# Decoder step with sparse attention: short matmuls of neighbouring requests issued side by side on the PE array

## The diff under test

Five edits, all of order and place; no arithmetic is changed.

1. Prompt index scores are issued in pairs (even and odd head), each pair waits for both relus of the pair before, and each `token_chunk` is cut in two (3 and 2 token tiles) so that one part follows each pair.
2. Sample index dots are issued for requests 2i and 2i+1 together, for both halves in a row, at the start of every second request.
3. Sample keys are turned and copied by halves of a pair of requests, and the logits of a pair and a half are issued with the two requests alternating. `sample_logits(i, hf)` now stands ahead of `turn_keys(i + 1, hf)`.
4. Sample values are issued page by page over four requests.
5. Places and loads follow: keys 5 move from `x0` to `spare1` and are loaded by SP right behind keys 4, keys 6 are loaded early into `x0`, keys 7 early by POOL into `r0`; values 4 and 5 wait for two turned requests, values 6 and 7 for six. Two of the 14 late pick rounds move ahead of the mLSTM normalisation on DVE.

```diff
+PICKS_NORM = 2
...
-        K_PLACE = (cq0, cq1, first0, first1, spare0, x0, cq0, first0)
-        V_PLACE = (odd0, odd1, x1, r1, spare1, r0, cq1, spare0)
+        K_PLACE = (cq0, cq1, first0, first1, spare0, spare1, x0, r0)
+        V_PLACE = (odd0, odd1, x1, r1, cq0, cq1, spare0, spare1)
...
                 sp.wait_ge(s_a_s, 4 * QH)
-                load_keys(5)
+                load_keys(6)
...
                 load_keys(4)
-                sp.wait_ge(s_kt_turned, 4)
-                load_keys(6)
-                sp.wait_ge(s_kt_turned, 4 * 3)
-                load_keys(7)
+                load_keys(5)
                 sp.wait_ge(s_kt_turned, 4 * DB)
                 load_slab(8)
-                sp.wait_ge(s_s_pv, 2)
+                sp.wait_ge(s_s_pv, 4)
                 load_slab(9)
                 sp.wait_ge(s_x_parked, 16)
-                sp.wait_ge(s_s_pv, 3)
                 sp.dma_start(x[:, :], x_spill).then_inc(s_x_parked, 16)
...
                 pool.wait_ge(s_c_sum, 1)
-                load_values(5)
+                for g in range(PAGES):
+                    row = pool.value_load(pages[0:1, 7 * PAGES + g:7 * PAGES + g + 1], min_val=0, max_val=POOL - 1)
+                    pool.dma_start(k_pages(7)[:, g, :], A["cache_k"][bass.ds(l * POOL + row, 1), :, :].rearrange("a p d -> p (a d)")).then_inc(k_in[7], 16)
...
-                pool.wait_ge(s_a_turned, 4)
-                pool.wait_ge(s_s_turned, 1)
+                pool.wait_ge(s_kt_turned, 4 * 2)
                 load_values(4)
-                pool.wait_ge(s_kt_turned, 4 * 2)
+                load_values(5)
+                pool.wait_ge(s_kt_turned, 4 * 6)
                 load_values(6)
-                pool.wait_ge(s_kt_turned, 4 * 5)
                 load_values(7)
...
+                for i in range(3 * IH // 2):
+                    if i >= 1:
+                        pe.wait_ge(s_relu_done, 2 * i)
+                    for n in (2 * i, 2 * i + 1):
...
+                    token_chunk(3, i // 2, range(0, 3) if i % 2 == 0 else range(3, 5))
...
+                    for b in (2 * i, 2 * i + 1):
+                        r0 = NS * (b % 4)
+                        pe.matmul(ps(5 + hf)[r0:r0 + NS, :], qiTs[:, b, :], kiTb[:, b % 2, 512 * hf:512 * hf + 512],
+                                  start=True, stop=True).then_inc(s_sdots, 1)
...
+                def sample_logits(i, hf):
+                    pe.wait_ge(s_kt_copied, 8 * i + 4 * hf + 4)
+                    g = i // 2
+                    for p in range(2):
+                        for u in range(2):
+                            b = 2 * i + u
+                            dst, keys = logit_parts(g, kTb[u])[hf]
+                            mm = pe.matmul(dst[NS * (b % 4):NS * (b % 4) + NS, :], s_q[:, p, b, :], keys[:, p, :], start=(p == 0), stop=False,
                                            skip_group_check=True)
                     mm.then_inc(s_s_log, 1)
...
+                    for pg in range(PAGES):
+                        for b in range(4 * g, 4 * g + 4):
+                            r0 = NS * (b % 4)
+                            if pg == 0:
+                                pe.wait_ge(v_in[b], 16 * PAGES)
+                            pe.matmul(s_value[g][r0:r0 + NS, :], s_pt[g][:, pg, r0:r0 + NS], v_pages(b)[:, pg, :], start=(pg == 0), stop=False)
...
+                for i in range(DB // 2):
+                    for hf in range(2):
+                        sample_logits(i, hf)
+                        if i + 1 < DB // 2:
+                            turn_keys(i + 1, hf)
+                    if i == 2:
                         finish_logits(0)
+                turn_probs(0)
                 pe.wait_ge(s_s_ptc, 1)
                 finish_logits(1)
+                sample_values(0)
+                turn_probs(1)
+                sample_values(1)
...
+                for _ in range(PICKS_NORM):
+                    pick_sample()
                 dve.wait_ge(s_prepared, 2)
                 dve.wait_ge(s_hrstd, 1)
```

More of the change, by code:

```diff
@@ L678, in low_out @@
                     elif m == 2:
[L679 removed]
+                        pool.wait_ge(s_s_pv, DB)
                     elif m >= 3:
@@ L1018, in _, with copy_keys @@
                 attention_high(3)
-                def copy_keys(b):
-                    for i in range(4):
-                        act.wait_ge(s_kt_turned, 4 * b + i + 1)
-                        if b >= 2 and i == 0:
-                            act.wait_ge(s_s_log, b - 1)
-                        act.activation(kTb[b % 2][:, i // 2, 512 * (i % 2):512 * (i % 2) + 512], ps(5 + i % 2), ACT.Copy).then_inc(s_kt_copied, 1)
+                def copy_keys(i, hf):
+                    if i >= 1:
+                        act.wait_ge(s_s_log, 2 * (i - 1) + hf + 1)
+                    for u in range(2):
+                        for p in range(2):
+                            act.wait_ge(s_kt_turned, 8 * i + 4 * hf + 2 * u + p + 1)
+                            act.activation(kTb[u][:, p, 512 * hf:512 * hf + 512], ps(5 + p), ACT.Copy).then_inc(s_kt_copied, 1)
                 def sample_probs(g):
@@ L1255, in _ @@
                 pe.wait_ge(s_idx_copied, 6)
-                for n in range(3 * IH):
-                    j, h = n // IH + 1, n % IH
-                    if n >= 2:
-                        pe.wait_ge(s_relu_done, n - 1)
-                    q0 = HD * (h % 2)
-                    pe.matmul(ps(5 + n % 2)[:, 0:(j + 1) * P], qiT[q0:q0 + HD, h // 2, j * P:(j + 1) * P],
-                              kiT[q0:q0 + HD, 0:(j + 1) * P], start=True, stop=True).then_inc(s_dots, 1)
-                    if n % 4 == 3:
-                        token_chunk(3, n // 4)
+                for i in range(3 * IH // 2):
+                    if i >= 1:
+                        pe.wait_ge(s_relu_done, 2 * i)
+                    for n in (2 * i, 2 * i + 1):
+                        j, h = n // IH + 1, n % IH
+                        q0 = HD * (h % 2)
+                        pe.matmul(ps(5 + n % 2)[:, 0:(j + 1) * P], qiT[q0:q0 + HD, h // 2, j * P:(j + 1) * P],
+                                  kiT[q0:q0 + HD, 0:(j + 1) * P], start=True, stop=True).then_inc(s_dots, 1)
+                    token_chunk(3, i // 2, range(0, 3) if i % 2 == 0 else range(3, 5))
                 def turn_index_keys(b, hf):
@@ L1274, in turn_index_keys, with index_dots @@
                     mm.then_inc(s_kiturn, 1)
[L1276 to L1278 removed]
+                def index_dots(i, hf):
+                    if i == 2 and hf == 0:
                         pe.wait_ge(s_srelu, 1)
[L1280 to L1282 removed]
+                    pe.wait_ge(s_kicopy, 4 * i + 3 + hf)
+                    for b in (2 * i, 2 * i + 1):
+                        r0 = NS * (b % 4)
+                        pe.matmul(ps(5 + hf)[r0:r0 + NS, :], qiTs[:, b, :], kiTb[:, b % 2, 512 * hf:512 * hf + 512],
+                                  start=True, stop=True).then_inc(s_sdots, 1)
                 fill = ([(3, 6)], [(3, 7)], [(4, 0), (4, 1)], [(4, 2)], [(4, 3)], [(4, 4), (4, 5)], [(4, 6)], [(4, 7)])
@@ L1555, in turn_probs, with sample_values @@
                     pe.transpose(ps(2)[0:NS, P:2 * P], s_prob[:, new:new + NS], ident).then_inc(s_s_pt, 1)
-                def sample_values(b):
-                    g, r0 = b // 4, NS * (b % 4)
+                def sample_values(g):
                     pe.wait_ge(s_s_ptc, g + 1)
-                    pe.wait_ge(v_in[b], 16 * PAGES)
-                    out = s_value[g][r0:r0 + NS, :]
                     for pg in range(PAGES):
-                        pe.matmul(out, s_pt[g][:, pg, r0:r0 + NS], v_pages(b)[:, pg, :], start=(pg == 0), stop=False)
-                    pe.matmul(out, s_pt[g][0:NS, 8, r0:r0 + NS], va[0:NS, 4, :], start=False, stop=True).then_inc(s_s_pv, 1)
@@ new lines, in sample_values @@
+                    for b in range(4 * g, 4 * g + 4):
+                        r0 = NS * (b % 4)
+                        pe.matmul(s_value[g][r0:r0 + NS, :], s_pt[g][0:NS, 8, r0:r0 + NS], va[0:NS, 4, :], start=False, stop=True).then_inc(s_s_pv, 1)
+                pe.wait_ge(s_a_copied, 4)
+                turn_keys(0, 0)
+                turn_keys(0, 1)
+                for i in range(DB // 2):
+                    for hf in range(2):
[3 more added lines that the diff above has]
+                    if i == 2:
@@ L1575, in _ @@
                         finish_logits(0)
+                turn_probs(0)
                 pe.wait_ge(s_s_ptc, 1)
                 finish_logits(1)
-                for b in range(DB):
-                    if b == 4:
-                        turn_probs(1)
-                    sample_values(b)
+                sample_values(0)
+                turn_probs(1)
+                sample_values(1)
                 for g in range(2):
@@ L1981, in _ @@
                 attention_low(3)
-                for _ in range(TOPK_S // 8 - PICKS_CONV - PICKS_TURN - len(PICKS_MEM)):
```

(6 more changed lines are left out.)

65 lines of the change are left out of this document (21 added, 44 removed).

## What the kernel has to compute

```python
def indexer_scores(qi, w, ki):                       # 8 index heads of 64
    dots = einsum('bthd,bsd->bths', qi, ki) * IDX_DIM ** -0.5
    return einsum('bth,bths->bts', w * IDX_HEADS ** -0.5, relu(dots))
def select_keys(...):                                # keep the top k visible keys
    scores = where(visible, indexer_scores(qi, w, ki), -inf)
    _, idx = top_k(scores, topk)                     # prompt 128, sample 256
def attend_selected(q, kg, vg, valid):               # 8 query heads, 4 kv heads of 64
    s = where(valid, einsum('btkgd,btnkd->btkgn', q, kg) * A_HEAD_DIM ** -0.5, -inf)
    return einsum('btkgn,btnkd->btkgd', softmax(s), vg)
```

## Where the time went without the edit

| | us |
|---|---|
| median of 3 runs (range) | 2084.21 (2080.41 to 2089.34) |
| profiled execution | 2089.83 |
| its span, first to last instruction | 2088.2 |
| PE busy in the span | 1941.4 (93%) |
| DVE busy | 1204.3 (58%) |
| ACT busy | 447.8 (21%) |
| POOL busy | 513.2 (25%) |
| mean granted PE clock | 0.944 |

### One profiled run, no edit

How to read it: one execution, slowest core, us unless ns; L and a number is a source line. 1 busy time by engine, 2 the same in 40 slices (tenths; PEclk the granted TensorE clock), 3 DMA queues, 4 the chain that set the end, 5 groups by cost and what they waited for, 6 DMA issues and landing times. The chain is left out here.

```text
span 2088.2 us, 31519 instructions
## 1 busy us (share of the span) xinstructions
PE 1941.4 (93%) x12011; PEld 1592.7 (76%) x12011; DVE 1204.3 (58%) x2100; ACT 447.8 (21%) x938; POOL 513.2 (25%) x468
## 2 busy tenths in 40 slices
PE   6999998888999999999989889898799999999998
PEld 5765676754499999989967556766445999999897
DVE  4677976579025554555367689755771345544653
ACT  2223323333102000040032223332330210000400
POOL 3643420224231211200056325102242312112000
PEclk9999998788999999999989999976899999999999
DMA  6220310217412223233322122102372222222433
GB/s 198 62 73 17 117 41 0 84 41 229 142 41 81 82 82 108 82 67 85 95 101 86 40 67 67 41 19 66 100 227 85 73 83 88 82 81 69 94 84 112
DMA packets 196185, 177.17 MB, mean 85 GB/s; under 512 B 42462, under 2 KB 170830, under 8 KB 195510
## 3 DMA queue, kind: packets, MB, share of 16 engines
q1 hardware_dynamic: 190646, 160.36, 24.8%
q0 software_dynamic: 5376, 14.69, 2.4%
HBM read 160.84 MB, written 14.17 MB: 84 GB/s over the span
## 5 line engine op out<-in xcount | busy, mean ns | idle before, releaser
L1171 PE MATMUL psum<-x_high,w_split_odd 128*128 128x272 f32 x1408 | 238.5, 289 | 2.3 <-DVE x_low L2041 2.3
L1171 PE MATMUL psum<-x_high,w_split_even 128*128 128x272 f32 x1408 | 237.6, 288 | 0.0
L775 POOL TENSOR_TENSOR rawr<-rawr,pen 128x544 f32<-128x544 f32 x44 | 98.5, 2239 | 467.1 <-ACT rawr L1060 467.1
L1152 PE MATMUL psum<-h_high,w_split_even 128*128 128x272 f32 x1232 | 205.1, 288 | 1.7 <-issue 1.7
L1171 PEld LDWEIGHTS psum<-x_high,w_split_odd 128*128 128x128 f32 x1408 | 199.8, 188 | 3.3 <-issue 3.1
L1171 PEld LDWEIGHTS psum<-x_high,w_split_even 128*128 128x128 f32 x1408 | 199.5, 188 | 0.0
L660 POOL TENSOR_TENSOR ring_low<-ring,h_high 128x512 fp32r<-128x512 f32 (+1 forms) x112 | 194.1, 1733 | 9.0
L1093 PE MATMUL psum<-h_high,x_high 128*128 128x512 f32 (+1 forms) x400 | 168.3, 421 | 17.1 <-DVE x_low L1630 17.1
L1152 PEld LDWEIGHTS psum<-h_high,w_split_even 128*128 128x128 f32 x1232 | 173.5, 188 | 2.6 <-issue 2.5
L2045 DVE TENSOR_TENSOR rawr<-psum,pen 128x544 f32<-128x544 f32 x44 | 31.9, 724 | 228.1 <-PE psum L1171 215.0
L1093 PE MATMUL psum<-h_high,x_low 128*128 128x512 f32 (+1 forms) x400 | 161.6, 404 | 0.0
(11 more groups left out here) (383 smaller groups left out, 3676.1 us busy)
## 6 DMA issues: line engine op xcount, KB each, us to landing
ring<-in_w_gate_up_dram SPq DMA_DIRECT2D x44, 1024.0 KB, 7.1
ring<-in_w_in_dram SPq DMA_DIRECT2D x15, 2048.0 KB, 8.0
ring<-in_w_down_dram SPq DMA_DIRECT2D x16, 1408.0 KB, 7.2
ring<-in_w_out_dram SPq DMA_DIRECT2D x4, 2048.0 KB, 8.3
cq<-in_cache_k_dram SPq DMA_DIRECT2D x48, 128.0 KB, 2.1
ring<-in_cache_k_dram SPq DMA_DIRECT2D x48, 128.0 KB, 2.8
x_spill<-x SPq DMA_DIRECT2D x2, 2176.0 KB, 11.6
x<-x_spill SPq DMA_DIRECT2D x2, 2176.0 KB, 9.6
```

Source lines behind the costliest of these rows:

```text
L775: pool.tensor_tensor(sig(f), sig(f), rstd_ffn.rearrange("p (h t) -> p h t", h=2), ALU.mult).then_inc(s_silu_scaled, 1)
L1152: mm = pe.matmul(out[:, 512 * hf:512 * hf + HALF], down_part(c, w)[:, cols], v[:, HALF * hf:HALF * hf + HALF], start=(k == 0 and q == 0), ...
L1171: mm = pe.matmul(out[:, 512 * hf:512 * hf + HALF], w_part(f, w)[:, k, u, :], v[:, k, HALF * hf:HALF * hf + HALF], start=(k == 0 and q == 0 ...
```

## Forecast, written ahead of the run

PE, busy for 93% of the span, sets the time by its own work. Gains of 21.4 (layer 1), 22.4 (layer 2) and 2 x 3.0 (prompt scores), less 0.5 (dots), make 49.3 us: 2084.2 to 2035, range 2012 to 2057.

## Measured

The kernel now needs 2.6% less time.

The changed kernel takes 2029.2 us (median of 5 runs, 2024.3 to 2043.3), the kernel before 2085.4 (5 runs beside it): ratio 0.9739, 95% interval 0.9714 to 0.9765, so 56 us or 2.6% faster. I had said 2035, 2012 to 2057, and 0.90 for faster. The profiled execution of the changed kernel is its slowest, 2043.3, with a span of 2041.6 against 2088.2: 46.6 us.

| start of (line before / after) | layer 1 | layer 2 |
|---|---|---|
| prompt index scores (L1261 / L1256) | +0.38 | -16.53 |
| first transposes of index keys (L1273 / L1267) | -4.90 | -21.77 |
| sums of sample scores (L1328 / L1322) | -3.81 | -22.39 |
| first state transposes (L1384 / L1378) | +0.48 | -23.27 |
| transposes of sample queries (L1490 / L1484) | +3.49 | -23.25 |

The account below looks back on a forecast made before the run.

Parts of the forecast that it names:

- Strips run at once, values: Sample values: four column strips overlap fully, so a group takes 4.4 us with changes of tile instead of 16.5.
- The rival of no more than twice the pace: Sample values: four strips give at most twice the pace, 3.5 us more a group, four times: 2049; chance 0.15.
- Logit steps: Sample logits: 8 passes on two strips overlap and take 1.85 us a step instead of 3.57.
- Top-k rounds: Two rounds moved ahead of the normalisation put off the head rows; PE starts the keys 5.26 us later.
- Keys 5: At L1522 PE newly waits for keys 5, 7.3 us (layer 1) and 6.3 (layer 2), then 2.5 us for half clock.
- The sum: Layer 1 from 483.47, first transposes to those behind the values: 68.7 us against 90.1, gaining 21.4; layer 2 gains 22.4.
- Prompt index scores: Prompt scores in pairs of heads gain 3.0 us a layer, between 2 and 3.8.
- the loss of 0.5 on the first eight matmuls: Prompt scores: the first eight matmuls hang on DVE; PE waits for relu 3 instead of relu 2, half a microsecond more.
- Index dots: Sample index dots save about 7 us of PE, but DVE's top-k ends the stretch: -0.5 us in all.
- DVE no longer waiting at L1778, and PE waiting there instead: Sign for the sample index dots: DVE's 1.49 us wait for PE in layer 1 goes, and PE waits for DVE.
- `x` and slab 9: Loads behind the first group of values land by 81, first wanted after 79.7 (`x`): costed at nothing.
- A change of strip drains nothing: Answers the rival that every change of strip drains the array, 12 us a layer: 2117, slower; chance 0.04.

Follow-up runs that it names:

- picks_back: The changed kernel, but with no top-k round moved ahead of the normalisation: ratio to the kernel before 0.9742 (0.9706 to 0.9777).

## Afterwards

### Why the prediction was right, point by point

- **Strips run at once, values.** Forecast 4.4 us a group, measured 3.59 at full clock plus 0.56 for the last passes; the stretch with this part alone gains 24.6 us (24.1 in my sum, 32.9 less 8.8). The rival of no more than twice the pace fell.
- **Logit steps.** 1.85 forecast, 1.84 measured.
- **Top-k rounds.** 5.26 forecast, 5.25 measured. As a cost of their own they are not real: picks_back takes them out and the time stays.
- **Keys 5.** 7.3 and 6.3 us forecast, 5.42 and 6.67 measured; half clock behind it 2.5 forecast, 2.6 and 2.2 measured. Taking the wait away gave 7 us a layer.
- **The sum.** From the first key transposes to the transposes behind the values I had 68.7 and 67.7 us a layer, the later start counted in; measured 65.33 + 5.25 = 70.6 and 62.06 + 5.25 = 67.3. In layer 1 the half clock comes a second time, at the second mask (3.23 us for 2.12) and in the first group of values (passes 0.43 apart until 548.8), some 3 us that layer 2 does not have (granted 0.56 from 541.39 to 548.82). The prediction has no such term; that the wait for keys 5 was 1.9 us shorter than forecast in this layer hides more than half of it, which is luck.
- **Prompt index scores: mis-sized.** I had 3.0 us a layer, outer bounds 2 to 3.8; the trace of the changed kernel shows 5.3 in both, the kernel with this part alone 4.0 and 5.2. The failed term is the loss of 0.5 on the first eight matmuls, taken from the later relu that PE waits for: its end did move by 0.56 us, but the two pairs and the projection passes behind it take 2.1 us less, which I had put at nothing. These 4.6 us in two layers are most of the difference between 49 forecast and 54 to 56 measured.
- **Index dots: right size, wrong reason.** -0.5 forecast, 1.0008 (0.9986 to 1.0030) measured. "DVE no longer waiting at L1778, and PE waiting there instead" is wrong: DVE still waits 1.4 us, and PE's gain went into waits for index pages. That the size came out is luck.
- **`x` and slab 9.** Costed at nothing, and there is no wait for them. A change of strip drains nothing: four passes start within 0.02 us. The Trainium skill, page "TensorEngine Tiling (Array Packing)", section "Key Properties", has a drain for a change of tiling mode and none for a change of tile alone. For the tile the trace agrees, by these 0.02 us; whether the 0.11 us over the cadence at the change from 128 to 32 rows (the last value passes start at 1550.84, the next at 1551.17) is a drain, no run here shows.

My own sum held what the runs then showed, and I did not say it: 13.8 us a layer for the logits against 5.26 + 7.3 + 2.5 + 1.4 = 16.5 that came only with them. The part of the change that touches most lines was worth nothing until the key loads fitted it.

### What to carry to other kernels

In this kernel matmuls that fill a quarter of the array's columns run four at a time at no other cost than their order, with up to four passes in a row on one strip; with eight in a row a group takes 8.09 us instead of 3.59. But a faster stretch asks earlier for everything that feeds it: lay out the loads for the new pace (here, two requests swapped between a place that is free early and one that is free late gave another 0.3 to 0.6%, the smaller of the two measurements not clear of noise), and price a rearrangement together with what has to move for it.

### What the runs showed of the hardware

- Float32 passes on four 32-column strips over the same 128 rows stream at full pace together: 64 passes of 256 columns in 3.59 us, where one strip has a pass every 0.217. Two strips with 512 columns: 8 passes in 1.84.
- Passes are handed out in program order, and a strip takes one running and three waiting ones before it holds up the rest. Runs of 2 and 4 passes cost nothing (3.59 and 3.66 us), runs of 8 make it 8.09. That three wait in front of three strips at once is seen in the runs of 4 (thirteenth pass 0.04 us after the first); that a fourth does not is inferred from the 0.89 us between strips in the runs of 8.
- From the prompt scores (131 to 133 us in all traces) to the sample queries (461 to 473) executions differ by 12 us, of which the kernels' own differences are at most some 5. From the sums of sample scores on, where the work on PE is the same in all kernels, it is 203.9 to 215.1 us, and 213.9 and 204.9 in the two layers of one trace. One kernel profiled twice took 327.2 and 333.8 us from the prompt scores on in layer 2, with a granted clock of 0.91 and 0.86 in its longest stretch. A profile difference of a few microseconds is then no evidence; the start of the same instruction, stretch by stretch, is.
- A load on one queue delays those on the other: the last value pages (128 KB) landed in 2.25 to 4.0 us when issued ahead of the 2048 KB slab on the other queue, and in 5.0 to 6.4 us when issued within 4 us behind it.
